# A three-branch decoder layer: projections placed beside the sparse attention, scoring products in pairs, and the mask applied by GpSimd

**Profiler page.** How to read it: one execution, slowest core, us unless ns; L and a number is a source line. 1 busy time by engine, 2 the same in 40 slices (tenths; PEclk the granted TensorE clock), 3 DMA queues, 4 the chain that set the end, 5 groups by cost and what they waited for, 6 DMA issues and landing times.

```text
span 2323.0 us, 30721 instructions; the slowest of 8 cores (2297.5 to 2323.0 us)
## 1 busy us (share of the span) xinstructions
PE 2039.2 (88%) x9472; PEld 876.2 (38%) x9472; DVE 959.3 (41%) x1476; ACT 938.3 (40%) x1782; POOL 381.2 (16%) x499
## 2 busy tenths in 40 slices
PE   2999988888888998989084999999989999999989
PEld 1777441222222222223031444444444444444434
DVE  2886134776685775949910101100641111111111
ACT  3886155566767675766043224612421111111000
POOL 0344541010000000000000100102522121211200
PEclk9999995587988797999587999999999999999999
DMA  8667320000000000000006977244346355363496
GB/s 191 191 192 146 46 30 1 1 1 1 1 1 1 1 1 1 1 1 1 0 1 130 142 109 109 37 73 77 51 74 103 55 82 82 58 106 55 70 201 152
DMA packets 108826, 149.48 MB, mean 64 GB/s; under 512 B 4992, under 2 KB 95360, under 8 KB 104064
## 3 DMA queue, kind: packets, MB, share of 16 engines
q0 software_dynamic: 93120, 90.64, 26.7%
q1 hardware_dynamic: 10656, 47.41, 7.0%
q10 hardware_dynamic: 4896, 9.46, 1.1%
HBM read 229.75 MB, written 8.39 MB: 103 GB/s over the span
## 4 chain that ended last, share of the span: by engine, by line
PE 73%; DVE 9%; DMA 6%; ACT 5%; issue 5%; POOL 2%; DVEq 0%; ACTq 0%; POOLq 0%; SPq 0%
PE ps L314 46%; PE ps L790 7%; PE ps L802 6%; DVE junkb L864 5%; PE ps L902 3%; ACT relu L815 3%; PE ps L917 3%; PE ps L904 2%; PE ps L918 2%; DMA w<-w_in 2%; DMA wkv<-w_in 2%; DMA w<-w_out 2%; PE ps L383 1%; POOL diag L826 1%; DVE xs L523 1%
## 5 line engine op out<-in xcount | busy, mean ns | idle before, releaser
L314 PE MATMUL ps<-hT,w 128*128 128x512 bf16 x2816 | 638.1, 384 | 43.1 <-DMA w<-w_in 36.9
L815 ACT ACTIVATE relu<-ps 128x512 bf16<-128x512 f32 x576 | 341.7, 598 | 225.3 <-PE ps L790 219.1
L864 DVE TENSOR_SCALAR_CACHE_REDUCE junkb<-S,bis 128x512 bf16<-128x512 f32 (+7 forms) x160 | 418.0, 2612 | 20.0 <-DVE bis L868 0.9
L314 PEld LDWEIGHTS ps<-hT,w 128*128 128x128 bf16 x2816 | 278.0, 99 | 383.5 <-issue 60.2
L802 PE MATMUL ps<-relu,diag 128*128 128x512 bf16 x576 | 254.5, 442 | 53.0 <-ACT relu L815 52.7
L790 PE MATMUL ps<-ikT,iqT 64*128 64x512 bf16 x576 | 252.5, 445 | 17.8 <-POOL diag L826 17.8
L1511 ACT ACTIVATE sg<-ps 128x512 f32<-128x512 f32 x96 | 57.2, 597 | 435.0 <-PE ps L314 435.0
L925 ACT ACTIVATE P<-ps 128x512 bf16<-128x512 f32 x288 | 171.5, 596 | 123.3 <-PE ps L904 122.3
L314 PE MATMUL ps<-w,hT 128*128 128x512 bf16 x768 | 171.6, 379 | 0.0
L1527 DVE TENSOR_TENSOR sg<-ps,sg 128x512 f32<-128x512 f32 x64 | 44.3, 692 | 287.1 <-PE ps L314 287.1
L940 POOL TENSOR_TENSOR BT<-osb,rsum 128x512 bf16<-128x512 f32 x16 | 20.3, 1266 | 829.5 <-ACT rsum L935 829.5
(11 more groups left out here) (198 smaller groups left out, 2030.3 us busy)
## 6 DMA issues: line engine op xcount, KB each, us to landing
w<-w_in POOLq DMA_DIRECT2D x28, 2048.0 KB, 16.4
x<-xall SPq DMA_DIRECT2D x32, 1024.0 KB, 5.9
w<-w_mkv POOLq DMA_DIRECT2D x4, 2048.0 KB, 20.1
xo<-xown SPq DMA_DIRECT2D x32, 256.0 KB, 7.3
w<-w_out POOLq DMA_DIRECT2D x4, 2048.0 KB, 24.5
y<-ot ACTq DMA_DIRECT2D x32, 256.0 KB, 6.8
wbr<-w_b POOLq DMA_DIRECT2D x4, 1024.0 KB, 20.3
wbr<-w_m POOLq DMA_DIRECT2D x4, 1024.0 KB, 20.4
```

What stands on the lines that cost most here:

```text
L314: i = e.matmul(self.bank(b)[:, 0:n], lhsT=lhs(k), rhs=rhs(k), start=(k == 0), stop=(k == kc - 1))
L815: e.activation(out=self.relu[n % 4], in_=self.bank(self.banks.of(("prod", i, n))), func=AF.Relu).then_inc(self.ACT.mark("relu", i, n), 1)
L864: e.tensor_scalar(out=self.junkb[:, 0:nk], in0=Sv, scalar1=mid, scalar2=0.0, op0=ALU.is_ge, op1=ALU.add, accum_out=cnt).then_inc(DVE.mark( ...
```

**Timings so far.**

| | before |
|---|---|
| time, median of 3 | 2331.29 us (2330.58 to 2536.54) |
| profiled execution, its own time | 2324.56 us |
| its span on the slowest core | 2323.0 us |
| granted clock, mean over the span, that core | 0.915 |
| PE busy | 2039.2 us (88%) |
| DVE busy | 959.3 us (41%) |
| ACT busy | 938.3 us (40%) |
| POOL busy | 381.2 us (16%) |
| the chain that ended last | PE 73%, DVE 9%, DMA 6%, ACT 5%, issue 5%, POOL 2% |

**Task.**

```python
proj = rms_norm(x, norm_gain) @ w_in
# B: score every key with a light indexer, keep the best 256 keys of each query
rel   = relu(einsum('bthd,bsd->bths', iq, ik) * IDX_DIM ** -0.5)     # 16 heads of 64
score = einsum('bth,bths->bts', iw, rel)                             # then causal mask
_, sel = top_k(score, 256)
logits = q . k_sel * B_HEAD_DIM ** -0.5      # 8 heads of 128 over 2 key/value heads
o_b    = softmax(logits) . v_sel * silu(b_z)
# A: u * (spatial mix of layer_norm(gelu(a_v))) * silu(a_z), with u = gelu(a_u)
# M: softmax(rms_norm(m_q) . rms_norm(mem_k)) . mem_v * silu(m_z)
merged = sigmoid(g_a) * y_a + sigmoid(g_b) * y_b + sigmoid(g_m) * y_m
x + merged @ w_out
```

**Modification.** Six parts go together. 48 projections (the gates of B, and u and z of branch A) move from stage 3 into stage 2: 32 of them are spread over the scoring, and 16 are put behind the attention of block 6, in quarters of weights of 1 MB. The scoring products of two heads are issued as a pair, on the two halves of TensorE's rows, into two adjacent banks, with one ReLU over both. The mask is kept as ones and zeros, the matmul that added it goes, and GpSimd multiplies it into the exponentials. The scoring of block i+2 is put before the attention of block i, and the two no longer alternate; the mask of block i comes ahead of both. Queries and index queries go through DRAM to free space. The memory tokens are normalized and transposed in stage 1.

```diff
     def dsa_order(self):
         order = self.idx_ticks(0) + self.idx_ticks(1)
         for i in range(NB):
-            a = self.att_ticks(i)
-            b = self.idx_ticks(i + 2) if i + 2 < NB else []
-            na = nb = 0
-            while na < len(a) or nb < len(b):
-                if nb == len(b) or (na < len(a) and na * len(b) <= nb * len(a)):
-                    order.append(a[na])
-                    na += 1
-                else:
-                    order.append(b[nb])
-                    nb += 1
+            order += [("mask", i, c8) for c8 in range((4 * (i + 1) + 7) // 8)]
+            if i + 2 < NB:
+                order += self.idx_ticks(i + 2)
+            order += self.att_ticks(i)
+            if i == NB - 2:
+                u0 = sum(self.FILL[:NB])
+                for f in range(16 * self.FILL[NB]):
+                    order += self.fill_ticks(u0 + f // 16, f % 16)
         return order
+    FILL = (2, 2, 4, 4, 4, 5, 6, 5, 16)
     def idx_ticks(self, i):
+        u0, nu = sum(self.FILL[:i]), self.FILL[i]
+        steps = 8 * (i + 1)
         ticks = [("prod0", i, 0)]
-        for n, (c, h) in enumerate(self.idx_steps(i)):
+        f = 0
+        for n, (c, p) in enumerate(self.idx_steps(i)):
             ticks.append(("idx", i, n))
-            if h == 1 and c > 0:
+            if p == 0 and c > 0:
                 ticks.append(("S", i, c - 1))
+            while f * steps < (n + 1) * nu * 16:
+                ticks += self.fill_ticks(u0 + f // 16, f % 16)
+                f += 1
         return ticks + [("S", i, i)]
+    def pe_fill(self, e, u, k):
+        kind, c, hs = self.fill_where(u)
+        if k == 0:
+            ...
+            b, before = self.banks.take(("fill", u), (self.ACT, "filled", u), (5, 7)[u % 2])
+            ...
+        i = e.matmul(self.bank(...), lhsT=self.wf[self.fill_load(u) % 2][:, k, wc:wc + 128], rhs=self.hT[:, k, hs], start=(k == 0), stop=(k == 15))
+    def act_fill(self, e, u):
+        ...
+        e.activation(out=out, in_=self.bank(...), func=AF.Gelu if kind == 1 else AF.Silu).then_inc(self.ACT.mark("filled", u), 1)
     def pe_prod(self, e, i, n):
...
+        c, p = self.idx_steps(i)[n]
+        b0 = n % 2 * 2
+        for sub in range(2):
+            half = slice(sub * 64, (sub + 1) * 64)
+            m = e.matmul(self.bank(b0 + sub), lhsT=self.iqb[i % 2][half, p, :], rhs=self.ikT[half, c * 512:(c + 1) * 512], start=True, stop=True)
     def act_relu(self, e, i, n):
...
-        e.activation(out=self.relu[n % 4], in_=self.bank(self.banks.of(("prod", i, n))), func=AF.Relu).then_inc(self.ACT.mark("relu", i, n), 1)
+        e.activation(out=self.relu[n % 2], in_=self.psum[:, b0:b0 + 2, :], func=AF.Relu).then_inc(self.ACT.mark("relu", i, n), 1)
     def pe_idx(self, e, i, n):
...
-        e.matmul(b, lhsT=self.diag[i % 2][:, h, :], rhs=self.relu[n % 4], start=(h == 0), stop=(h == 15 and not last)).then_inc(self.PE.mark("wsum", i, n), 1)
+        for sub in range(2):
+            m = e.matmul(b, lhsT=self.diag[i % 2][:, 2 * p + sub, :], rhs=self.relu[n % 2][:, sub, :], start=(p + sub == 0), stop=(p == 7 and sub == 1 and not last))
     def pe_logit(self, e, i, n):
-        b, before = self.banks.take(("logit", i, n), (self.ACT, "P", i, n), 3 + n % 2)
+        b, before = self.banks.take(("logit", i, n), (self.ACT, "P", i, n), n % 4)
...
-        e.matmul(lg4, lhsT=self.kT[:, kvh, kt * 128:(kt + 1) * 128], rhs=self.qT[:, 4 * kvh:4 * kvh + 4, i * 128:(i + 1) * 128], start=True, stop=False)
-        e.wait_ge(*self.DVE.at("negmT", i, kt // 8))
-        e.matmul(lg4, lhsT=self.ident, rhs=self.negmT[:, kt, :].unsqueeze(1).to_broadcast([128, 4, 128]), start=False, stop=True).then_inc(self.PE.mark("logit", i, n), 1)
+        e.matmul(lg4, lhsT=self.kT[:, kvh, kt * 128:(kt + 1) * 128], rhs=self.qb[i % 2][:, 4 * kvh:4 * kvh + 4, :], start=True, stop=True).then_inc(self.PE.mark("logit", i, n), 1)
     def pe_att(self, e, i, n):
...
-        e.wait_ge(*self.ACT.at("P", i, n))
+        e.wait_ge(*self.POOL.at("Pm", i, n))
+    def pool_p(self, e, i, n):
+        kvh, kt = self.att_steps(i)[n]
+        e.wait_ge(*self.ACT.at("P", i, n))
+        e.wait_ge(*self.DVE.at("keepT", i, kt // 8))
+        p4 = self.Pb[n % 4].rearrange("p (h t) -> p h t", h=4)
+        e.tensor_tensor(out=p4, in0=p4, in1=self.keepT[:, kt, :].unsqueeze(1).to_broadcast([128, 4, 128]), op=ALU.mult).then_inc(self.POOL.mark("Pm", i, n), 1)
     def pool_fin(self, e, i, kvh):
         e.wait_ge(*self.ACT.at("rs", i, kvh))
+        e.tensor_tensor(out=self.osb, in0=self.osb, in1=self.rsum, op=ALU.mult).then_inc(self.POOL.mark("on", i, kvh), 1)
+        e.wait_ge(*self.POOL.at("on", i, kvh))
+        e.wait_ge(*self.ACT.at("filled", 7 if i < 4 else 15))
         four = lambda ap: ap.rearrange("p (h t) -> p h t", h=4)
-        e.tensor_tensor(out=self.BT[:, 4 * kvh:4 * kvh + 4, i * 128:(i + 1) * 128], in0=four(self.osb[kvh]), in1=four(self.rsum[kvh]), op=ALU.mult).then_inc(self.POOL.mark("BT", i, kvh), 1)
+        bt = self.BT[:, 4 * kvh:4 * kvh + 4, i * 128:(i + 1) * 128]
+        e.tensor_tensor(out=bt, in0=four(self.osb), in1=bt, op=ALU.mult).then_inc(self.POOL.mark("BT", i, kvh), 1)
```

More of the change, by code:

```diff
@@ L120, in __init__ @@
         self.WKV = self.counter("wkv_in", 16)
-        self.W = [self.counter(f"w{i}_in", 16) for i in range(3)]
+        self.W = [self.counter(f"w{i}_in", 16) for i in range(2)]
+        self.WL = [self.counter(f"wl{i}_in", 16) for i in range(3)]
         self.WB = [self.counter(f"wb{i}_in", 16) for i in range(2)]
+        self.WF = [self.counter(f"wf{i}_in", 16) for i in range(2)]
+        self.SPILL = [self.counter(f"spill{i}_out", 16) for i in range(4)]
+        self.IQ = [self.counter(f"iq{i}_in", 16) for i in range(2)]
+        self.Q = [self.counter(f"q{i}_in", 16) for i in range(2)]
         self.CM = self.counter("mask_in", 16)
@@ L182, in plan @@
         self.BT = m.tile("BT", [8, NOWN], BF16)
[L183 to L205, removed]
-        self.x = [m.tile(f"x{i}", [D], F32) for i in range(4)]
[L207 to L212, removed]
+        r_top = m.top
+        KB = 1024
+        self.wbuf = [m.tile(f"wq{i}", [16, 512], BF16) for i in range(2)]
+        self.x = [m.tile(f"x{i}", [D], F32) for i in range(4)]
         xs_top = m.top
@@ L228, in plan @@
         self.posf = m.tile("posf", [32], F32)
+        m.top = bt_top
+        self.hTt = [m.tile(f"hTt{i}", [16, 128], BF16) for i in range(3)]
+        self.kn = [m.tile(f"kn{i}", [4, 256], BF16) for i in range(2)]
+        assert m.top == r_top
         m.top = xs_top
         self.qn = [m.tile(f"qn{i}", [512], BF16) for i in range(4)]
-        m.top = wbase
+        self.qst = [m.tile(f"qst{i}", [4, 128], BF16) for i in range(4)]
+        m.top = r_top
         self.identf = m.tile("identf", [128], F32)
-        m.top = wbase + 16 * 512 * 2
+        m.top = r_top + 16 * KB
@@ L235, in plan @@
         self.trig = [m.tile(f"trig{i}", [32, 24], F32) for i in range(5)]
         self.trig_i = self.trig[1].bitcast(I32)
-        assert m.top <= b1_top
-        m.top = b1_top
+        assert m.top <= r_top + 32 * KB
+        m.top = r_top
+        self.AT = m.tile("AT", [8, NOWN], BF16)
+        l1_top = m.top
+        self.diag = [m.tile(f"diag{i}", [16, 128], BF16) for i in range(2)]
+        self.relu = [m.tile(f"relu{i}", [2, 512], BF16) for i in range(2)]
+        self.iqb = [m.tile(f"iqb{i}", [8, 128], BF16) for i in range(2)]
@@ new lines, in plan @@
+        s1_top = m.top
+        S1 = m.tile("S1", [SEQ], F32)
+        l0_top = m.top
+        self.wf = [m.tile(f"wf{i}", [16, 256], BF16) for i in range(2)]
+        s0_top = m.top
+        assert s0_top == xs_top
+        self.Sb = [m.tile("S0", [SEQ - 512], F32), S1]
+        self.osb = m.tile("osb", [512], F32)
+        self.rsum = m.tile("rsum", [512], F32)
+        self.qb = [m.tile("qb0", [8, 128], BF16)]
+        m.top = r_top + 84 * KB
+        self.memT = m.tile("memT", [16, 256], BF16)
@@ new lines, in plan @@
+        n_top = m.top
+        self.keepT = m.tile("keepT", [32, 128], BF16)
+        self.Pb = [m.tile(f"P{i}", [512], BF16) for i in range(4)]
+        junk_top = m.top
+        self.junkb = m.tile("junkb", [SEQ // 2], BF16).bitcast(mybir.dt.uint8)
+        m.top = junk_top
+        self.lmin = m.tile("lmin", [512], F32)
+        self.keep = m.tile("keep", [1024], BF16)
+        self.qb.append(m.tile("qb1", [8, 128], BF16))
+        self.zr = [m.tile(f"zr{i}", [512], BF16) for i in range(4)]
@@ L241, in plan @@
+        small_top = m.top
+        self.gms = m.tile("gms", [8], F32)
+        self.vsm = [m.tile(f"vsm{i}", [16], F32) for i in range(4)]
+        m.top = l0_top
+        self.wbuf_late = [m.tile("wl0", [16, 512], BF16)]
+        m.top = l1_top
+        self.wbuf_late.append(m.tile("wl1", [16, 512], BF16))
+        m.top = s1_top
         self.MT = m.tile("MT", [8, NOWN], BF16)
-        self.AT = m.tile("AT", [8, NOWN], BF16)
```

(107 more changed lines are left out.)

354 lines of the change are left out of this document (156 added, 198 removed).

**After the run.** New time over old: 1.0301, so slower.

| | before | after |
|---|---|---|
| time, median | 2331.15 us | 2402.32 us |
| ratio of the times, 95% interval | | 1.0301 (1.0281 to 1.0322) |
| span of the profiled execution, slowest core | 2323.0 us | 2400.9 us |
| sparse attention, from the first scoring product to the last sum | 352 to 1239 us | 356 to 1498 us |
| tail, to the end | 1084 us | 902 us |

The kernel became 3.0% slower. The tail gave 182 us back, close to what leaves it; the sparse attention grew by 255 us and starts 4 us later. Now and then an execution of a kernel is some per cent longer, with a lower clock on the cores of one die; the comparisons here are between executions without that.

A forecast was written before the change was run, and what follows sets the result against it. The prediction took TensorE order, stage by stage, as the bound: 352 + 5 + 995 (sparse attention) + 870 (tail) = 2222 us at full clock, raised for lower clock to 2265 us, range 2190 to 2350.

The forecast's parts named there:

- faster as the likeliest: Whole kernel: faster by over 2% had chance 0.54, within 2% 0.32, slower by over 2% 0.14.
- the price of an attention step: Sparse attention, 288 steps: a chain of about 2.7 us for two steps, 1.35 us each, 390 us.
- the allowance of 43 us for the clock: Attention at clock 0.50: about 1.7 us a step, 100 us more in all, of which somewhat under half was taken.
- An end of a head group: Sparse attention: sixteen ends drain the chain, 5 us each, 80 us.
- The turns from one phase to the next: Between scoring and attention: masks in a row 30 us, eight diagonal builds 29 us, reloads 10 us, among others.
- The scoring: Sparse attention, 288 pairs: four matmuls and 1.8 of a projection on TensorE, near 1.4 us a pair, 400 us.
- these table switches: Scoring: ScalarE's table switches for the projections' activations fall on its path; part of the case for 2400 us.
- The argument that 171 us leave the tail: Tail: 48 projections of 16 matmuls leave it, 768 x 0.223 = 171 us.
- The sixteen projections in the last threshold search: TensorE during VectorE's last threshold search, idle for some 70 us before: sixteen projections take 55 us.
- The tail: Projections after sparse attention: falls from 1085 to about 870 us, with 30 us of late weights gone.
- strongest way: Slower case: half clock through attention and part of scoring, table switches on ScalarE's path, 2400 us; slower by over 2% 0.14.

**Why the prediction was wrong.**

The prediction gave 2265 us, with a range of 2190 to 2350, and faster as the likeliest. The kernel takes 2402 us, 3.0% more than before.

**The main cause of the outcome** is the mask's move from TensorE to GpSimd. With the mask added by a matmul again and all else as changed, the kernel took 2194.8 us, 5.8% less than before: the product costs 207 us net. It stands in a chain of work of which each part waits for the one before: sums, logit, exponential (0.60 us), product (1.15 us), and 0.14 to 0.20 us at each of three handovers. TensorE waits for the product before 222 of the 288 steps, 238.4 us in all. With one logit issued ahead the chain takes 3.06 us for two steps, 1.53 us each, and 1.85 us each where the clock stands at 0.50, against 0.99 us on average with the mask on TensorE. With three logits ahead the kernel took 2276 us at a pitch of 1.11 us: 126 of the 207 us are the wait on the chain, and not GpSimd's rate. The matmul that was saved is 0.215 us a step, 62 us in all.

**The step that failed is the price of an attention step, 1.35 us.** The mechanism was right, a chain of two steps with one logit ahead. Its size was too small: the prediction put 2.7 us for the two steps, and they take 3.06 us at full clock, because the three handovers are 0.49 us together and the sum had next to nothing for them. On average, at both clocks and with the ends of head groups taken out, a step took 1.67 us. Over the 280 steps of the stretches that is 89 us more than 1.35 us a step, by estimate 50 of them the longer chain, (1.53 - 1.35) x 280, and 39 the lower clock, (1.67 - 1.53) x 280; the allowance of 43 us for the clock was about right, and covers that part alone. An end of a head group was put at 5 us and takes some 5.4 us. With the eight ends that lie inside the blocks the prediction had 390 + 40 + 43 = 473 us for the attention's stretches, and they measured 510, 37 us more. This is the largest of five terms that all came out short; no one of them alone carries the time out of the range of 2190 to 2350 us.

**The turns from one phase to the next** came out short too. The prediction had masks 30, diagonal builds 29, reloads 10, the eight ends of a block 40 and a start of 5, 114 us; the turns take 138 us. At the five turns from attention to scoring, and at the one from the attention of block 5 to that of block 6, 12.1 to 13.6 us pass between the last exponential and the next phase's first ReLU or exponential: the end of the head group, the mask blocks that go back and forth between VectorE and TensorE, and, before a scoring, the diagonal build. The way from a scoring to the attention behind it takes 4.7 to 5.2 us each time, and the prediction had no term for it. The timeline of the kernel after shows a turn to scoring, from the last sum to the first product.

```profile
1022.03 0.38 PE L1062 MATMUL ps<-P,ones 128*128 128x512 bf16 x1
...
1022.56 0.60 ACT L1084 ACTIVATE osb<-ps 128x512 f32<-128x512 f32 x1 [2.24 <-PE ps L1062]
...
1023.41 0.81 PE L1039 MATMUL ps<-ident,keep 128*128 128x128 bf16 x8 [1.00 <-ACT osb L1084]
...
1025.00 1.33 DVE L1023 TENSOR_SCALAR keep<-S,bis 128x1024 bf16<-128x1024 f32 x1
...
1026.47 1.01 PE L1039 MATMUL ps<-ident,keep 128*128 128x128 bf16 x8 [2.25 <-DVE keep L1023]
1027.29 3.61 POOL L972 TENSOR_TENSOR diag<-ident,iwf 128x2048 bf16<-128x2048 bf16 x1
...
1028.20 3.26 DVE L1023 TENSOR_SCALAR keep<-S,bis 128x1024 bf16<-128x1024 f32 x1
...
1031.60 1.01 PE L1039 MATMUL ps<-ident,keep 128*128 128x128 bf16 x8 [4.12 <-DVE keep L1023]
...
1032.55 1.03 PE L932 MATMUL ps<-ikT,iqb 64*128 64x512 bf16 x4
```

**The scoring** was put at 400 us, 1.4 us a pair with TensorE as its bound, and took 429. The 32 projections were charged as pure TensorE time; what was missing is that ScalarE loads a table and activates before it goes on, and TensorE waits up to 2.8 us at the end of a projection. The prediction named these table switches, but only in its case for the other side. With the 32 left out the stretches took 328 us and the whole kernel 116 to 120 us less, so moving these projections out of the tail (32 x 16 matmuls at 0.223 us, 114 us there) gained nothing. The argument that 171 us leave the tail is right, and is no gain in itself.

**The sixteen projections in the last threshold search** were put at 55 us. They take 55 us, but with the mask of block 7 behind them it is 70 us from the last exponential to the next. VectorE's search ends at 1349 us, beside the first 30 us of the projections, so that much of TensorE's time there is hidden, where it had stood idle for 70 us before; it is the only part of the 171 us for which that was found.

**The tail** was to fall to 870 us and fell to 902. The weights still come late: TensorE waits 19.4 us for them after the change, by the list of waits from 1490 to 1700 us, where it had waited 36.9 us, and the prediction had counted 30 us as gone. The rest of the difference was not split.

```profile
PE ps L330 <- DMA wl<-w_in: 19.4, 2, 10.9
```

Together: attention 37, turns 24, scoring 29, the sixteen 15, tail 32: 2265 becomes 2402, where 2402 was measured. The side that came true was the prediction's own "strongest way" of 2400 us, and that its number fits is partly luck: the table switches did fall on the path, but the clock in the scoring stayed at 0.82 to 0.97, and only the attention ran at 0.61 to 0.82. A range that ends at 2350 left out a case that the text itself described.

**On the order.** The order alone, in the kernel before, costs 185 us (2517.3 us): there the single products in a row run at half clock, 1.08 us each. The changed kernel doesn't pay that: its pairs score at a clock of 0.82 to 0.97. And the kernel before with the product on GpSimd alone, in the old alternating order, took 2572.7 us, so no order tried here hides it.

The Trainium skill, "GPSIMD Engine Reference", section 3.1, puts a two-input elementwise operation of this engine at about 2.6 cycles an element at 1.2 GHz; an estimate from that page is 1.1 us for 512 elements, and the trace has 1.15 us. The same page's section 8 says that VectorE is structurally about twice as fast for elementwise work. The trace agrees on the first; VectorE was not tried for this product.

**What to carry to other kernels.**

An operation that is handed to an idle engine costs nothing only if nobody waits for it. Put inside the chain from one matmul to the next, a product of 1.15 us that saved a matmul of 0.215 us cost 207 us; count the chain with its handovers, divide it by the steps in flight (one logit issued ahead makes two), and compare it with the engine's own rate before choosing the engine. Work moved under another stage is a gain only where its engine is idle: 16 projections placed beside a search on VectorE were hidden for as long as it ran, 30 of their 55 us, and 32 placed where TensorE was already busy cost about 3.7 us each, as much as in the tail.

**What the runs showed of the hardware.**

- Two products of 64 rows on the two halves of TensorE's rows run at the same time: two matmuls start together and take 0.39 us, where one takes 0.39 us too; the 576 products of the changed kernel, 419 ns each on average, fill only 119.9 us. The Trainium skill, "TensorEngine Tiling (Array Packing)", section "Key Properties", says that different tiles can load weights and multiply in parallel; the trace agrees.
- A TensorE that is busy without a break can stay at half clock. In the kernel before with only the order changed, 222 matmuls of 512 columns, every second one of 64 rows, filled 119.81 of 120 us at a granted clock of 0.50 (the 1.2 GHz level), and so through 613 us of scoring. The same matmuls issued in pairs, without any projection between them and with one ReLU over both banks, ran at 0.97 in the same block, though TensorE was busy there for only 58.05 of 72 us. The Trainium skill, "TensorE: Matmul & The Clock Gate", Part 1, says that activity releases the throttle; here being busy by the record did not release it. Which property of that form does so was not isolated.
- With the mask on GpSimd in the alternating order, TensorE waited for it in the attention steps (0.83 us in the one looked at), and the clock stood at 0.50 from 500 to 600 us, where it had been 0.86 with the mask on TensorE. That the waits are the cause was not isolated.
- VectorE's comparison of 128x1024 from SBUF takes 0.75 us before the change (1006.69 us in that trace), 1.33 us while GpSimd multiplies for a part of it, and 3.26 us beside GpSimd's diagonal build of 3.61 us, which it outlasts by 0.56 us. The counting pass over 3584 columns took 3.95 us with and without a GpSimd product beside it. The Trainium skill, "GPSIMD Engine Reference", section 1, says that GpSimd shares its SBUF interfaces with VectorE and that they contend in some modes of VectorE; the trace agrees for the comparison.
